# W_o's last columns as two blocks with a place each, and whole matrices in a layer's first pair

### What does this kernel compute?

```python
gates = jax.nn.sigmoid(gz)                       # g_a, g_f
x = x + (g_a * ya + g_f * yf) @ w_o[l]           # w_o[l]: 1024 x 1024
h2 = rms_norm(x, ln2_g[l])
# router: top-1 of 4 groups, then top-2 of the 8 experts in it
for g in range(N_GROUPS):
    a = einsum('td,edf->tef', h, w_gate[g])      # 1024 x 512 for each expert
    u = einsum('td,edf->tef', h, w_up[g])
    hid = silu(a) * u * gate[:, g, :, None]
    out = out + einsum('tef,efd->td', hid, w_down[g])
x = x + out
```

### What does the change do?

Chunk 13 (W_o's last 512 columns) becomes two blocks of 256 columns. The first has its raw and low part in the first half of slot 0 and its high part in the second half of slot 0; the second has slot 5 in the same way. Both token tiles run the first block, then both the second, and slot 0 is released after the first block. Pair 0 of a layer leaves `BY_HALVES`: it loads one matrix of one expert in a chunk, and TensorE uses it as it does the pairs between. The last pair stays by halves.

```diff
--- before.py
+++ after.py
@@ -84,9 +84,10 @@
 
 
 PLACE_OF = chunk_places()
-BY_HALVES = (0, NP - 1)
+BY_HALVES = (NP - 1,)
 PLACES = list(range(SLOTS)) + ["A", "B", "C", "D"]
-FRONT_FILLS = {m: SLOT_OF.count(m) for m in PLACES}
+FRONT_FILLS = {m: SLOT_OF.count(m) + (m == 5) for m in PLACES}
+LAST_SLOTS = (0, 5)
 LAYER_FILLS = {m: FRONT_FILLS[m] + PLACE_OF.count(m) for m in PLACES}
 QUARTERS = 4
 SPLITS = FRONT * QUARTERS
@@ -321,6 +322,7 @@
         gate_ready, spread_psum, spread_sb = sem("gate_ready"), sem("spread_psum"), sem("spread_sb")
         down_hi_ready = sem("down_hi_ready")
         comb_psum, logits_read, x_saved = sem("comb_psum"), sem("logits_read"), sem("x_saved")
+        wo_left = sem("wo_left")
         x_hi_ready, x_rest_ready, x_mid_ready, x_lo_ready = (sem("x_hi_ready"), sem("x_rest_ready"), sem("x_mid_ready"),
                                                              sem("x_lo_ready"))
         x_back_dve, x_back_act = sem("x_back_dve"), sem("x_back_act")
@@ -436,6 +438,8 @@
                 held = [k for k in range(6 * p + i) if PLACE_OF[k] == m]
                 if held:
                     return pair_used(l * NP + held[-1] // 6, held[-1] % 6)
+                if m == 0:
+                    return wo_left, l + 1
                 if m == "C":
                     return s_psum, l * MAPS + 2 * DIFF + 4
                 if m == "D":
@@ -468,7 +472,11 @@
                     else:
                         h = 512 * (n - W_O)
                         src = of_layer(w_o, l)[:, :, h:h + 512].rearrange("a (c p) n -> p (a c) n", p=P)
-                    if first and n == 0:
+                    if n == FRONT - 1:
+                        for m, at in zip(LAST_SLOTS, (0, 256)):
+                            sp.dma_start(ring[:, m, 0:CHUNK // 2].rearrange("p (c n) -> p c n", c=KD),
+                                         src[:, :, at:at + 256]).then_inc(landed[m], 16)
+                    elif first and n == 0:
                         half = KD // 2
                         sp.dma_start(dst[:, 0:half, :], src[:, 0:half, :]).then_inc(w_first, 16)
                         sp.dma_start(dst[:, half:KD, :], src[:, half:KD, :]).then_inc(landed[SLOT_OF[n]], 16)
@@ -613,6 +621,13 @@
                             act.wait_ge(*front_used(l, before[-1]))
                         elif n == W_O:
                             act.wait_ge(*front_used(l, 9))
+                    if n == FRONT - 1:
+                        m = LAST_SLOTS[q // 2]
+                        if q:
+                            act.wait_ge(landed[m], (l * LAYER_FILLS[m] + 1) * 16)
+                        act.activation(ring_split[:, m, CHUNK // 2:CHUNK], ring[:, m, 0:CHUNK // 2],
+                                       ACT.Copy).then_inc(w_hi, quarters)
+                        return
                     act.activation(part_of(ring_split, HI_SLOT[n], q, quarters), part_of(ring, SLOT_OF[n], q, quarters),
                                    ACT.Copy).then_inc(w_hi, quarters)
 
@@ -836,6 +851,12 @@
                 def split_lo(n, q, quarters):
 
                     dve.wait_ge(w_hi, l * SPLITS + (QUARTERS * n + q + quarters))
+                    if n == FRONT - 1:
+                        m = LAST_SLOTS[q // 2]
+                        dve.tensor_tensor(ring_split[:, m, 0:CHUNK // 2], ring[:, m, 0:CHUNK // 2],
+                                          ring_split[:, m, CHUNK // 2:CHUNK].bitcast(F32),
+                                          ALU.subtract).then_inc(w_lo, quarters)
+                        return
                     dve.tensor_tensor(part_of(ring_split, SLOT_OF[n], q, quarters), part_of(ring, SLOT_OF[n], q, quarters),
                                       part_of(ring_split, HI_SLOT[n], q, quarters).bitcast(F32),
                                       ALU.subtract).then_inc(w_lo, quarters)
@@ -1581,32 +1602,42 @@
                     if h == 1:
                         last.then_inc(logits_psum, 1)
 
-                for g in range(4):
-                    t, h = g % 2, g // 2
-
-                    def before(c):
-
-                        if h == 0 and c % 2 == 0:
-                            pe.wait_ge(merged_lo_ready, l * 4 + (c // 2 + 1))
-                        if c % 4 == 0:
-                            split_done(W_O + h, 2 + c // 2)
-
-                    def midway(c):
-                        if c == KD // 2:
-                            residual_transposes(1, 0) if g == 2 else residual_transposes(0, 1)
-                            if g == 3:
-                                router_logits(1, 0)
-                    m = [(merged_hi[:, c, P * t:P * (t + 1)], merged_lo[:, c, P * t:P * (t + 1)]) for c in range(KD)]
-                    def both_of(c):
-                        before(c)
-                        midway(c)
-                    group3(ps[:, 4 + 2 * t + h, :], list(zip(m, chunk(W_O + h, slice(0, 512)))),
-                           [before, None, both_of, midway][g]).then_inc(wo_psum, 1)
-                    if g == 1:
-                        residual_transposes(0, 0)
-                    if g == 2:
-                        pe.wait_ge(late_in, 16 * LATE)
-                        router_logits(0, 0)
+                def merged(t):
+                    return [(merged_hi[:, c, P * t:P * (t + 1)], merged_lo[:, c, P * t:P * (t + 1)]) for c in range(KD)]
+
+                def last_columns(j):
+
+                    hi, lo = [ring_split[:, LAST_SLOTS[j], at:at + CHUNK // 2].rearrange("p (c n) -> p c n", c=KD)
+                              for at in (CHUNK // 2, 0)]
+                    return [(hi[:, c, :], lo[:, c, :]) for c in range(KD)]
+
+                def first_columns_ready(c):
+                    if c % 2 == 0:
+                        pe.wait_ge(merged_lo_ready, l * 4 + (c // 2 + 1))
+                    if c % 4 == 0:
+                        split_done(W_O, 2 + c // 2)
+
+                def second_tile_midway(c):
+                    if c == KD // 2:
+                        residual_transposes(1, 0)
+
+                def last_midway(c):
+                    if c == KD // 2:
+                        residual_transposes(0, 1)
+                        router_logits(1, 0)
+
+                for t in range(TT):
+                    group3(ps[:, 4 + 2 * t, :], list(zip(merged(t), chunk(W_O, slice(0, 512)))),
+                           None if t else first_columns_ready).then_inc(wo_psum, 1)
+                residual_transposes(0, 0)
+                split_done(W_O + 1, 2)
+                group3(ps[:, 5, 0:256], list(zip(merged(0), last_columns(0))))
+                group3(ps[:, 7, 0:256], list(zip(merged(1), last_columns(0))), second_tile_midway).then_inc(wo_left, 1)
+                pe.wait_ge(late_in, 16 * LATE)
+                router_logits(0, 0)
+                split_done(W_O + 1, 4)
+                group3(ps[:, 5, 256:512], list(zip(merged(0), last_columns(1)))).then_inc(wo_psum, 1)
+                group3(ps[:, 7, 256:512], list(zip(merged(1), last_columns(1))), last_midway).then_inc(wo_psum, 1)
                 router_logits(0, 1)
                 residual_transposes(1, 1)
                 router_logits(1, 1)
```

### What does the profiler show before the change?

How to read it: one execution, slowest core, us unless ns; L and a number is a source line. 1 busy time by engine, 2 the same in 40 slices (tenths; PEclk the granted TensorE clock), 3 DMA queues, 4 the chain that set the end, 5 groups by cost and what they waited for, 6 DMA issues and landing times.

```text
span 1330.9 us, 18134 instructions
## 1 busy us (share of the span) xinstructions
PE 1273.0 (96%) x7805; PEld 744.3 (56%) x7805; DVE 502.8 (38%) x1020; ACT 314.8 (24%) x510; POOL 71.9 (5%) x59
## 2 busy tenths in 40 slices
PE   7999999999999998999999999999999999999997
PEld 6788996444444443444378899944444444444342
DVE  6968774122112211112189687642211221112111
ACT  5546542101010100100164556320101110100011
POOL 1410003000000000000024000120000000000000
PEclk9999998999999998999999999999999999999999
DMA  8543568999999999999945336789999999999996
GB/s 260 211 160 127 191 257 367 416 426 427 429 426 428 425 428 427 428 427 424 413 174 183 132 122 228 306 369 429 426 428 427 428 426 426 428 428 428 426 423 258
DMA packets 67016, 465.64 MB, mean 350 GB/s; under 512 B 11091, under 2 KB 12149, under 8 KB 39285
## 3 DMA queue, kind: packets, MB, share of 16 engines
q1 hardware_dynamic: 66000, 464.15, 84.7%
q10 hardware_dynamic: 932, 0.28, 0.1%
HBM read 463.37 MB, written 1.05 MB: 349 GB/s over the span
## 4 chain that ended last, share of the span: by engine, by line
PE 65%; DMA 25%; DVE 5%; DVEq 2%; ACT 2%; issue 1%; POOL 1%; SPq 0%; ACTq 0%
PE ps L1643 32%; DMA ring<-in_w_exp_up_dram 14%; PE ps L1344 7%; DMA ring<-in_w_exp_gate_dram 6%; PE ps L1357 6%; PE ps L1359 6%; PE ps L1358 6%; DMA ring<-in_w_exp_down_dram 3%; PE ps L1740 3%; PE ps L1713 2%; DMA ring<-in_w_in_dram 1%; DVE ring_split L839 1%; ACT ring_split L616 1%; PE ps L1700 1%; POOL rstd L550 1%
## 5 line engine op out<-in xcount | busy, mean ns | idle before, releaser
L1643 PE MATMUL ps<-ring,qkd 128*64 128x512 f32 x1216 | 344.3, 602 | 14.0 <-DMA ring<-in_w_exp_gate_dram 9.4
L1643 PEld LDWEIGHTS ps<-ring,qkd 128*64 128x64 f32 x1216 | 111.4, 139 | 150.4 <-issue 150.1
L1357 PE MATMUL ps<-ring_split 128*128 128x256 f32 (+1 forms) x448 | 152.3, 340 | 6.9 <-DVE ring_split L839 5.4
L1643 PE MATMUL ps<-ring,qkT 128*64 128x512 f32 x512 | 155.8, 595 | 0.5 <-DMA ring<-in_w_exp_down_dram 0.5
L1359 PE MATMUL ps<-ring_split 128*128 128x256 f32 (+1 forms) x448 | 147.2, 329 | 0.0
L1358 PE MATMUL ps<-ring_split 128*128 128x256 f32 (+1 forms) x448 | 147.1, 328 | 0.0
L839 DVE TENSOR_TENSOR ring_split<-ring,ring_split 128x2048 fp32r<-128x2048 f32 (+1 forms) x64 | 128.1, 2021 | 7.3 <-ACT ring_split L616 7.2
L1232 DVE SCALAR_TENSOR_TENSOR qkT_split<-ps,slot_gate,qkd_split 128x512 fp32r<-128x512 f32 x64 | 48.1, 751 | 206.8 <-ACT qkd_split L751 206.8
L1198 DVE TENSOR_TENSOR pick<-slot_no,place 128x128 bf16<-128x128 f32 x64 | 15.8, 288 | 251.1 <-PE ps L1344 250.9
L1214 DVE SCALAR_TENSOR_TENSOR qkT<-ps,slot_rstd,qkT 128x512 f32<-128x512 f32 x32 | 36.2, 1131 | 193.1 <-PE ps L1643 193.1
L616 ACT ACTIVATE ring_split<-ring 128x2048 fp32r<-128x2048 f32 (+1 forms) x64 | 106.5, 1692 | 7.5 <-DMA ring<-in_w_in_dram 7.4
(11 more groups left out here) (274 smaller groups left out, 1810.9 us busy)
## 6 DMA issues: line engine op xcount, KB each, us to landing
ring<-in_w_exp_up_dram SPq DMA_DIRECT2D x40, 2048.0 KB, 30.9
ring<-in_w_exp_down_dram SPq DMA_DIRECT2D x40, 2048.0 KB, 30.9
ring<-in_w_exp_gate_dram SPq DMA_DIRECT2D x36, 2048.0 KB, 26.4
ring<-in_w_in_dram SPq DMA_DIRECT2D x19, 2048.0 KB, 8.1
qkT<-in_w_exp_gate_dram SPq DMA_DIRECT2D x8, 2048.0 KB, 27.3
vq<-in_w_exp_gate_dram SPq DMA_DIRECT2D x8, 2048.0 KB, 22.6
gT<-in_w_exp_up_dram SPq DMA_DIRECT2D x6, 2048.0 KB, 22.0
xr_hT<-in_w_exp_up_dram SPq DMA_DIRECT2D x6, 2048.0 KB, 27.2
```

What stands on the lines that cost most here:

```text
L1357: mm(out_ap, a_hi, b_hi, start=(i == 0), stop=False)
L1643: last = mm(ps[half, bank, :], a[:, half], b[e], start=(i == 0), stop=(i == len(parts) - 1))
```

### How fast was the old version?

| | before |
|---|---|
| time, median of 3 (lowest to highest) | 1333.84 us (1332.51 to 1337.65) |
| the profiled execution: time / span | 1332.67 us / 1330.9 us |
| granted TensorE clock, mean | 0.989 |
| PE busy, share of the span | 1273.0 us, 96% |
| DVE busy / ACT busy | 502.8 us, 38% / 314.8 us, 24% |
| moved by DMA, mean rate | 465.64 MB, 350 GB/s |
| share of the chain that ended last: PE / DMA | 65% / 25% |

### What was expected?

The prediction took the expert stage to be bound by weight transfers near 427 GB/s; twice 3.3 us, 6.6 us, plus some tenths for the residual on 1333.8 us gave 1340.9 us, range 1331.5 to 1345.

### What happened to the run time?

Slower: a run takes 0.89% more time than it did.

| | time, median (lowest to highest) | ratio to the kernel before | 95% interval |
|---|---|---|---|
| before, run beside the changed kernel | 1336.49 us (1332.51 to 1337.95, 6 runs) | 1 | |
| the changed kernel | 1347.21 us (1344.8 to 1351.09, 6 runs) | 1.0089 | 1.0073 to 1.0105 |

The change makes the kernel slower by 0.89%, or 11.9 us (0.0089 x 1336.49), with an interval of 9.8 to 14.0 us. The profiled executions differ by 1346.9 - 1330.9 = 16.0 us of span, more than the medians: the one of before took 1332.67 us, near the lowest of its runs, and the one of the changed kernel 1348.61 us, near its highest.

A forecast was written before the change was run, and what follows sets the result against it.

The forecast's parts named there:

- pair 0's places released later: Expert stage, each layer: C and place 1 free later with whole matrices, stream 3.3 us behind per layer, 6.6 us in all.
- the closed hole: Weight stream around W_O's end: some 3.3 us lost per layer closes, but comes back, larger, before C and place 1.
- The rival: Expert stage: PE's places free early enough and closed holes count, 1333.8 - 6.6 = 1327 us; faster by over 0.5%: chance 0.11.
- the cost of W_o's two blocks: W_O's last columns: twice the matmuls cost PE nothing booked; residual's second half nearer W_O's end adds some tenths of a us.

### Why was the prediction wrong?

The prediction said: slower, 1340.9 us, 1331.5 to 1345. The kernel became slower, but by 11.9 us and not by 7.1 (1340.9 - 1333.8), and 1347.21 lies above the range.

The 11.9 us have two causes of about equal size. That pair 0 of a layer uses whole matrices and so releases its places later costs 6.5 us alone (4.3 to 8.7). W_o's last columns in two blocks cost 6.0 us alone (3.7 to 8.4). The first was forecast; the second was booked as almost nothing.

**The first cause, pair 0's places released later, was right in mechanism and size.** The prediction had it that the expert stage is bound by its transfers, that by halves the first gate and the first up chunk of pair 0 free their places midway through their matmuls, with whole matrices 3.5 us later, and that the stream then runs 3.3 us behind in each layer, 6.6 in all. With the whole matrices alone the kernel took 1341.83 us, 0.49% or 6.5 us more than before. With W_o's blocks kept and pair 0 by halves it took 1340.05 us; with only the release of pair 0's places put late on top of that, 1347.16 us, as the whole change (ratios 1.0095 and 1.0089), so it is the time of the release and not how the matrices are loaded. With all gate and up places released only after the last up matmul it took 1358.72.

**That the closed hole gives nothing was right.** The prediction said that the 3.3 us in which the stream of weights stood still after W_o would come back in front of the next places. With slot 0 freed early and pair 0 by halves, the rates stay at 287 GB/s and more right after W_o and fall to 147 and 164 some 18 and 24 us behind W_o's end, and the kernel is not faster but 0.45% slower (1340.05 us). By 600 us it has moved 0.64 MB less than the kernel before, not more. The rival, that the closed hole counts and the time is 1327 us, is refuted.

**The step that failed is the cost of W_o's two blocks, a term that was sized too small.** The prediction said that the same columns in twice the matmuls cost PE nothing, and gave "some tenths" to the residual's second half that comes nearer to W_o's end. Alone, the blocks cost 6.0 us (3.7 to 8.4), and that is half of the whole loss: 0.45% and 0.49% add up to 0.94%, and 0.89% was measured for both together. What the profiled executions show of it:

- 1.15 us in layer 0 and 0.5 in layer 1 by which pair 0 starts later against W_o's start. In layer 0 the greater part is an overlap: the mean square on DVE took 2.25 us instead of 1.23, while POOL worked on x_lo, a part of what the gather reads; 0.74 of the 1.15 us lie behind the last residual. The prediction saw the work come nearer and did not ask what it would then run beside.
- A stop of 2.94 us in PE between the first transposes of layer 1. It comes with the jump over layer 0's overflow branch (code for experts with more than 64 tokens, not taken here): 96 instructions that are never executed, put into that branch of the kernel before, bring a stop of 3.10 us and 0.33% (2.4 to 6.4 us); without the jump the stop is gone. The profile's queue of instructions moved 65 packets of 16 KB in the changed kernel and 64 before. The Trainium skill, "Runtime: NRT & Kernel Launch", section "Instruction fetch mechanics", says that code comes in blocks of 16 KB (256 instructions) and that a taken branch to a block that isn't held has to wait for its fetch. The trace agrees: one packet of 16 KB starts 0.5 us into the stop, takes 1.16 us, and PE goes on 1.3 us after it. The same order stands in all six kernels that show the stop. That PE waits for this fetch is inferred from the order in time. The price in the total is less sure: without the jump the ratio was 1.0031 in place of 1.0045 with the blocks alone, and 1.0094 in place of 1.0089 with the whole change.
- A lower clock, told next. These parts overlap and need not add up to 6.0 us; no run parts them.

**The clock was not in the sum.** The mean granted clock is 0.990 for the 43 executions of the kernel before that ran beside the experiments and 0.990 for the four with whole matrices alone, but 0.986 for the five with the blocks alone and 0.987 for the six of the changed kernel. It is 0.987 and 0.986 without the jump, with the blocks alone and with the whole change, and 0.987 in the twelve of the kernel before with its code moved. Between executions of one and the same kernel, a clock lower by 0.001 goes with 0.9 us more. At that rate a clock lower by 0.003 is about 3 us of the 11.9, an estimate from 96 executions. It comes with the blocks, and with the moved code, and not with the whole matrices; why the clock is lower there isn't shown.

Which matmuls a low stretch hits differs from kernel to kernel. The last down matmuls of layer 0 in the changed kernel, then these and layer 1's gather in the kernel before (the chain: start us, us, what):

```profile
664.43 8.81 PE ps L1744 x32
```

```profile
657.82 7.11 PE ps L1713 x32
...
881.41 2.84 PE ps L1344 x48
```

The same 32 matmuls take 8.81 us where a stretch at half the granted clock (1.2 GHz of 2.4) falls on them, and 7.11 where it doesn't; the gather took 4.47 us in the changed kernel and 2.84 before. Both traces have such stretches: the mean granted clock is 0.988 in that of the changed kernel and 0.989 in that of before. In the changed kernel's profiled execution more of them lie where PE sets the pace, behind a wait for transfers or for routing. This makes about 4.5 us of the 16.0 between the two profiled executions: 6.3 for the holes (3.0 and 3.3 in the two layers), 1.7 for routing, 2.9 for the stop, 1.1 for the very first weights and about 4.5 for the clock come to 16.5, less some tenths that the last layer's end gave back. The split between holes and clock is an estimate; for the medians the mean clocks above are the better measure.

### What carries over to other kernels?

When a stream of loads is the limit and the places for it are few, ask of each change when every place is released, in the order in which the stream needs them; an earlier start only moves the wait to the next place that isn't free. Here a release 3.5 us later at the start of a stage was forecast to cost 3.3 us at its end, in each of two layers, and 6.5 us (4.3 to 8.7) were measured for both. A change that adds instructions or shifts a small operation can have two costs off the arithmetic: what the shifted operation now runs beside, and where the code behind a jump comes to lie; a never-executed filler in the untouched kernel tests the second by itself.

### What did the runs show that was not expected?

A jump over a branch that is never taken cost PE 2.9 to 3.7 us or nothing, by where the code lay: nothing in the kernel before and with whole matrices alone, 2.94 and 3.18 us with 96 instructions more ahead of it, 3.10 with 96 more in the skipped branch, 3.65 with both and 160 in the branch. And two operations on different engines, neither of which waits for the other in the program, held each other up: in layer 0 DVE's mean square took 2.25 us in place of 1.23, in layer 1 POOL's two subtractions took 3.25 us in place of 2.28.
